# Forget-gate decay of a three-group attention layer: projected with an earlier unit, and summed in token layout

**Profiler page.** The page is one execution under the profiler, slowest core; times in us unless marked ns, Lnnn a source line. Parts: engine busy times, 40 slices in busy tenths (PEclk is TensorE's granted clock), DMA queues, the critical chain, the costliest instruction groups (busy, mean ns, idle before and its releaser), DMA issues.

```text
span 397.4 us, 6170 instructions; the slowest of 8 cores (392.9 to 397.4 us)
## 1 busy us (share of the span) xinstructions
PE 375.3 (94%) x2106; PEld 316.9 (80%) x2106; DVE 259.9 (65%) x482; ACT 259.9 (65%) x515; POOL 126.5 (32%) x154
## 2 busy tenths in 40 slices
PE   8999979999999999999879999999999698979996
PEld 5778857788888999999757778887888597869884
DVE  3545448655568587668974746496668767874683
ACT  4665798655458665755993655595657867667771
POOL 0111110202311255154332232234215335347273
PEclk9999999999999999999989999999999989989999
DMA  7999585220014510003604407151365443427341
GB/s 184 281 312 283 156 265 133 106 55 27 27 28 134 134 29 0 2 2 74 195 3 130 126 9 238 29 158 56 106 190 185 152 149 114 167 86 229 88 155 54
DMA packets 23918, 48.21 MB, mean 121 GB/s; under 512 B 2752, under 2 KB 3264, under 8 KB 23888
## 3 DMA queue, kind: packets, MB, share of 16 engines
q1 hardware_dynamic: 23648, 47.69, 39.8%
q0 software_dynamic: 96, 0.01, 0.1%
q10 hardware_dynamic: 144, 0.13, 0.1%
HBM read 47.26 MB, written 0.56 MB: 120 GB/s over the span
## 4 chain that ended last, share of the span: by engine, by line
PE 59%; DVE 12%; DMA 12%; ACT 8%; issue 6%; POOL 0%; SPq 0%; ACTq 0%; DVEq 0%; POOLq 0%
PE ps L1297 28%; PE ps L1347 5%; PE ps L1388 4%; PE ps L1428 4%; PE ps L1397 4%; PE ps L1410 4%; PE ps L1315 4%; DMA wraw<-w_qg 4%; DMA rawkv<-xT 3%; PE ps L1332 3%; DMA wraw<-w_kv 2%; DVE wkv L1055 2%; PE ps L1360 2%; DMA rb<-decay_scratch 2%; DVE pt L1181 1%
## 5 line engine op out<-in xcount | busy, mean ns | idle before, releaser
L1297 PE MATMUL ps<-wkv,xs 128*128 128x512 f32 (+2 forms) x1002 | 227.3, 367 | 1.6 <-DVE wkv L1055 1.4
L1297 PEld LDWEIGHTS ps<-wkv,xs 128*128 128x128 f32 x1002 | 167.8, 190 | 31.4 <-DVE wkv L1055 3.1
L1055 DVE TENSOR_TENSOR wqg<-wraw,wqg 128x512 fp32r<-128x512 f32 x48 | 37.8, 787 | 11.0 <-ACT wqg L861 10.4
L763 POOL TENSOR_TENSOR kmr<-kms,mhalf 128x4 f32<-128x4 f32 x26 | 29.9, 1149 | 47.0 <-DVE kms L1070 46.6
L1347 PE MATMUL ps<-wqg,xs 128*128 128x512 f32 x144 | 42.0, 400 | 0.2 <-DVE wqg L1055 0.2
L1181 DVE TENSOR_TENSOR pt<-ps,pt 128x512 fp32r<-128x512 f32 (+1 forms) x42 | 26.6, 641 | 21.5 <-ACT pt L995 21.0
L1055 DVE TENSOR_TENSOR wkv<-wraw,wkv 128x512 fp32r<-128x512 f32 (+1 forms) x51 | 35.1, 710 | 8.4 <-ACT wkv L861 7.8
L799 POOL TENSOR_TENSOR z<-z,rb 128x1024 f32<-128x1024 f32 x8 | 17.5, 2184 | 71.2 <-DVE rb L1175 71.2
L861 ACT ACTIVATE wkv<-wraw 128x512 fp32r<-128x512 f32 (+1 forms) x57 | 34.2, 629 | 5.7 <-DMA wraw<-w_kv 5.4
L995 ACT ACTIVATE pt<-ps 128x512 fp32r<-128x512 f32 (+1 forms) x42 | 23.2, 559 | 22.4 <-PE ps L1397 22.2
L1102 DVE SCALAR_TENSOR_TENSOR kst<-ps,gain,kst 64x256 fp32r<-64x256 f32 x52 | 25.1, 483 | 16.9 <-ACT kst L946 15.7
(11 more groups left out here) (136 smaller groups left out, 535.7 us busy)
## 6 DMA issues: line engine op xcount, KB each, us to landing
wraw<-w_qg SPq DMA_DIRECT2D x48, 256.0 KB, 4.8
wraw<-w_kv SPq DMA_DIRECT2D x39, 256.0 KB, 6.0
wraw<-w_o SPq DMA_DIRECT2D x24, 256.0 KB, 3.6
rb<-decay_scratch SPq DMA_DIRECT2D x8, 512.0 KB, 5.4
rawkv<-xT SPq DMA_DIRECT2D x15, 256.0 KB, 7.1
wraw<-w_kvf SPq DMA_DIRECT2D x8, 260.0 KB, 2.7
z<-xn SPq DMA_DIRECT2D x4, 512.0 KB, 8.5
rb<-xn SPq DMA_DIRECT2D x4, 512.0 KB, 5.6
```

What stands on the lines that cost most here:

```text
L763: nc.gpsimd.tensor_tensor(kmr[:, i % 4, :], kms[:, :], mhalf[:, 0:HU], ALU.pow).then_inc(s_kmr, 1)
L1055: nc.vector.tensor_tensor(lo, shaped(chunk_raw(c), lo), hi.bitcast(F32), ALU.subtract).then_inc(s_wlo, 1)
L1297: ins = nc.tensor.matmul(ps[:, at, 0:w0], xk, wkv[:, k, w, 0:w0], **flags)
```

**Starting point.**

| what | before |
|---|---|
| median time of 2 runs | 398.48 us (398.07 to 398.89) |
| profiled execution: time; span | 399.44 us; 397.4 us (cores 392.9 to 397.4) |
| busy: PE, DVE, ACT, POOL | 375.3 (94%), 259.9 (65%), 259.9 (65%), 126.5 us (32%) |
| chain that ended last, by engine | PE 59%, DVE 12%, DMA 12%, ACT 8%, issue 6% |
| HBM | 120 GB/s over the span |

**Computes.**

```python
h = rmsnorm(x, norm_g)                       # x: (1, 1024, 1024)
proj = einsum('bsd,dp->bsp', h, w_in)        # q, k, v, gate of 3 groups, and f_logit: 8 columns, one per FoX head
...
log_f = log_sigmoid(f_logit + b_forget)      # (1024, 8)
cum = cumsum(log_f, axis=tokens)
z = q @ k.T * 64**-0.5 + cum[query] - cum[key]        # causal
p = softmax(z); o = p @ v
```

**Change tried.** The forget columns are projected with unit 1 (`FU = 1`) in place of unit 2. The logits stay in token layout, `fraw` 128x(8 heads x 8 blocks). Bias, softplus and the sums over the blocks behind run there on 128x64; the sum over later tokens inside a block is four small matmuls, with a triangle and with ones, on a high and a low part. The result is 64x128 in PSUM, gets its mask from a column, and goes to DRAM as before. The mask's DMA of a whole row falls away, three small loads become one (`consts`), and the table `AT` has new values for nearly all steps.

```diff
-FU = 2
+FU = 1
+FOX0 = 2
...
-    t = start[FU + 1]
-    at(t - 1 + AT["mask"], "mask")
-    at(t + AT["fturn"], "fturn", 0)
-    at(t + AT["fturn"] + 0.05, "fturn", 1)
-    at(t + AT["decay"], "softplus")
-    at(t + AT["decay"] + AT["decay_sum"], "decay")
+    t = start[FU + 1] + AT["softplus"]
+    at(t, "softplus")
+    at(t + AT["fsum"], "fsum")
+    at(t + AT["fsum"] + AT["fturn"], "fturn")
+    at(t + AT["fsum"] + AT["fturn"] + 0.01, "decay")
...
-        fraw = sb("fraw", [P, NB, HG])
+        fraw = sb("fraw", [P, HG, NB])
+        fhl = sb("fhl", [P, 2, 2 * HG * NB], F32R)
+        tri = sb("tri", [P, P + 2], F32R)
...
                 if kind == "decay":
-                    sp.wait_ge(s_fc, 2)
-                    sp.dma_start(decay_d, rb[0:HG, 0:SEQ]).then_inc(s_fd, 16)
+                    sp.wait_ge(s_evac, TURN["fturn",] + 1)
+                    sp.dma_start(decay_d.rearrange("h (b t) -> (h b) t", t=P), decs).then_inc(s_fd, 16)
...
-                if kind == "fturn":
-                    h = step[1]
-                    row = rb[0:HG, h * HALF:(h + 1) * HALF]
-                    act.wait_ge(s_w, len(WEIGH))
-                    act.wait_ge(s_turn, TURN[step] + 1)
-                    nc.scalar.activation(row, psT(TURN[step])[0:HG, :], ACT.Abs, bias=bf[:, 0:1]).then_inc(s_hi, 1)
                 if kind == "softplus":
 
-                    row = rb[0:HG, 0:SEQ]
-                    act.wait_ge(s_hi, SPLIT["fturn", 1] + 1)
-                    nc.scalar.activation(row, row, ACT.Exp, scale=-1.0).then_inc(s_fa, 1)
+                    act.wait_ge(s_fx, 1)
+                    nc.scalar.activation(fa, fraw[:, :, :], ACT.Abs).then_inc(s_fa, 1)
                     act.wait_ge(s_fa, 1)
-                    nc.scalar.activation(row, row, ACT.Ln, bias=1.0).then_inc(s_fa, 1)
+                    nc.scalar.activation(fa, fa, ACT.Exp, scale=-1.0).then_inc(s_fa, 1)
+                    act.wait_ge(s_fa, 2)
+                    nc.scalar.activation(fa, fa, ACT.Ln, bias=1.0).then_inc(s_fa, 1)
+                if kind == "fsum":
+                    act.wait_ge(s_fl, 6)
+                    nc.scalar.activation(fhl[:, 0, :], fboth, ACT.Copy).then_inc(s_fh, 1)
...
+                if kind == "fsum":
+
+                    dve.wait_ge(s_fa, 3)
+                    nc.vector.memset(fbehind[:, :, OWN:NB], 0.0).then_inc(s_fl, 1)
+                    nc.vector.scalar_tensor_tensor(out=fbehind[:, :, 0:OWN], in0=fraw[:, :, 1:NB], scalar=0.0, in1=fa[:, :, 1:NB],
+                                                   op0=ALU.min, op1=ALU.subtract).then_inc(s_fl, 1)
+                    nc.vector.scalar_tensor_tensor(out=fsum, in0=fraw[:, :, :], scalar=0.0, in1=fa,
+                                                   op0=ALU.min, op1=ALU.subtract).then_inc(s_fl, 1)
+                    for i, d in enumerate((1, 2, 4)):
+                        dve.wait_ge(s_fl, 3 + i)
+                        nc.vector.tensor_tensor(fbehind[:, :, 0:NB - d], fbehind[:, :, 0:NB - d], fbehind[:, :, d:NB],
+                                                ALU.add).then_inc(s_fl, 1)
+                    dve.wait_ge(s_fh, 1)
+                    nc.vector.tensor_tensor(fhl[:, 1, :], fboth, fhl[:, 0, :].bitcast(F32), ALU.subtract).then_inc(s_fo, 1)
...
-                if kind == "decay":
-
-                    row, l = rb[0:HG, 0:SEQ], z[0:HG, :]
-                    dve.wait_ge(s_fa, 2)
-                    dve.wait_ge(s_fl, 1)
-                    nc.vector.tensor_tensor(l, l, row, ALU.subtract).then_inc(s_fl, 1)
-                    dve.wait_ge(s_fl, 2)
-                    back = z[0:HG, 1:SEQ][:, ::-1]
-                    nc.vector.memset(rb[0:HG, SEQ - 1:SEQ], 0.0).then_inc(s_fc, 1)
-                    nc.vector.tensor_tensor_scan(out=rb[0:HG, 0:SEQ - 1][:, ::-1], data0=back, data1=back, initial=0.0,
-                                                 op0=ALU.add, op1=ALU.bypass).then_inc(s_fc, 1)
...
                 if kind == "fturn":
-                    h = step[1]
                     m = TURN[step]
-                    pe.wait_ge(s_kvev, EVAC["kvev", FU, 4 * h + 3] + 1)
-                    for b in range(4):
-                        ins = nc.tensor.transpose(psT(m)[0:HG, b * P:(b + 1) * P], fraw[:, 4 * h + b, :], ident[:, :])
+                    pe.wait_ge(s_fo, 1)
+                    pe.wait_ge(s_tri, 3)
+                    n = HG * NB
+                    ones = tri[:, P:P + 1].broadcast_to([P, P])
+                    for q, (v, at, right) in enumerate(((0, 0, tri[:, 0:P]), (1, 0, tri[:, 0:P]), (0, n, ones), (1, n, ones))):
+                        ins = nc.tensor.matmul(psT(m)[0:n, 0:P], fhl[:, v, at:at + n], right, start=(q == 0), stop=(q == 3))
                     ins.then_inc(s_turn, 1)
```

More of the change, by code:

```diff
@@ L82, in width @@
     return P * len(blocks(n // HU))
[L87 to L92, removed]
[15 rows of a table removed]
[L108 to L114, removed]
@@ new lines @@
+AT = {"p0": 1.223, "kv1": -0.084, "kv1b": 0.109, "bl": 0.724, "rw0": -0.447, "xk": 0.761, "x1": 0.389, "x1k": 0.986,
+      "n0": 1.26, "nk": 1.019, "nl": 0.377, "nlk": 0.238, "lead": 0.831, "k1": 0.431, "kvev": 2.319, "knorm": -0.006,
+      "kturn_stick": 1.02, "kturn": 1.284, "qg": 1.48, "qgw": 3.9, "kvw": 1.85, "qev": -3.087, "qturn": 0.896,
+      "first": 0.001, "first_2": 1.266, "span": 1.564, "span_2": 1.397, "span_3": 1.097, "span_4": 0.542,
+      "lag": -0.816, "half": 0.336, "values": 0.456, "recip": 2.327, "weigh": 1.419, "vsplit": 2.82, "gfin": -0.295,
[17 rows of a table added]
+      "rsl": 0.244, "k1b": 0.217, "wox": 0.72, "woxk": 0.495, "wok": 0.252, "wokk": -0.704, "wog": 1.121,
+      "wogk": 0.608, "wov": -0.403, "wovk": 0.215, "wor": 0.338, "work": 0.191, "wolo_x": -1.251, "wolo_k": 0.259,
+      "wolo_g": -1.118, "wolo_v": -0.214, "wolo_r": 0.28, "wo0": -0.108, "wo": 0.112, "wo_late": 3.433,
+      "wo_last": 4.404, "vl": 0.184, "vlk": 0.216, "vals": 0.455, "vstep": 0.291, "vev": 0.09, "first_4": 0.767,
+      "q1": 0.433, "pq": 0.405, "qg_2": 0.948, "kscale": 0.368, "vev_1": 0.966, "softplus": 1.679, "fsum": 0.976,
+      "fturn": 0.402}
@@ L168, in plan @@
                 if u == FU:
-                    at(t + AT["vev_2"], "vev", u, b)
+                    at(t + AT["vev_1"], "vev", u, b)
                     t -= 0.5
@@ L201, in plan @@
                 else:
-                    at((s - 0.3 if u == FU else s - 0.9) if i == 0 else s - when("span", u) + 0.06, "bias", n)
+                    at((s - 0.3 if u == FOX0 else s - 0.9) if i == 0 else s - when("span", u) + 0.06, "bias", n)
                 at(s + when("recip", u), "recip", n)
@@ L270 @@
 TURN = order("kturn", "qturn", "fturn", "pturn", "gturn")
-SPLIT = order("kturn", "qturn", "fturn", "pturn")
+SPLIT = order("kturn", "qturn", "pturn")
 EVAC = order("kvev")
@@ L366, in half_blocks, with build @@
     return bl[:4] if h == 0 else bl[4:]
-def build(nc, xT, xn, own, w_kvf, w_kv, w_qg, w_o, xfirst, gains, b_forget, keymask, valid, band_bias, out):
+def build(nc, xT, xn, own, w_kvf, w_kv, w_qg, w_o, xfirst, consts, band_bias, out):
     decay_d = nc.dram_tensor("decay_scratch", (HG, SEQ), F32).ap()
@@ L398, in build, with fcols @@
         ident = sb("ident", [P, P])
-        fraw = sb("fraw", [P, NB, HG])
+        fraw = sb("fraw", [P, HG, NB])
+        fhl = sb("fhl", [P, 2, 2 * HG * NB], F32R)
+        tri = sb("tri", [P, P + 2], F32R)
         x0 = sb("x0", [P, KT + 2 * P])
         gcol = x0[:, 0:KT]
-        gain = sb("gain", [P, 4])
-        okc = sb("okc", [P, NB])
-        bf = sb("bf", [HG, 1])
+        def fcols(i):
+            return x0[:, KT + i * HG * NB:KT + (i + 1) * HG * NB].rearrange("p (h b) -> p h b", b=NB)
+        fsum, fbehind, fa = fcols(0), fcols(1), fcols(2)
+        fboth = x0[:, KT:KT + 2 * HG * NB]
+        decs = x0[0:HG * NB, KT + P:KT + 2 * P]
+        cst = sb("cst", [P, 4 + NB + HG + 1])
+        gain, okc, bfb, unseen = cst[:, 0:4], cst[:, 4:4 + NB], cst[:, 4 + NB:4 + NB + HG], cst[0:HG * NB, 4 + NB + HG:]
         rs = sb("rs", [P, NB])
@@ L428, in of_v @@
             return rawkv[:, vslot(u, b0):vslot(u, b1), :].rearrange("p a c -> p (a c)")
-        maskrow = of_v(FU + 1, 4, NB)[0:HG, :]
         late_bias = of_v(LU - 1, 0, NB)[:, 0:(HU - 1) * BANDW].rearrange("p (i c) -> p i c", i=HU - 1)
@@ L489, in build @@
         s_qn = sem("s_qn")
-        s_mask = sem("s_mask")
+        s_fx = sem("s_fx")
         s_fa = sem("s_fa")
         s_fl = sem("s_fl")
-        s_fc = sem("s_fc")
+        s_fh = sem("s_fh")
+        s_fo = sem("s_fo")
+        s_tri = sem("s_tri")
         s_fd = sem("s_fd")
@@ L680, in _ @@
                     sp.dma_start(rowbuf[b % 2], xn[b]).then_inc(s_row[b % 2], 16)
[L681 to L684, removed]
                 if kind == "decay":
-                    sp.wait_ge(s_fc, 2)
-                    sp.dma_start(decay_d, rb[0:HG, 0:SEQ]).then_inc(s_fd, 16)
+                    sp.wait_ge(s_evac, TURN["fturn",] + 1)
```

(78 more changed lines are left out.)

1 line of the change is left out of this document (removed), and 32 rows, old and new, of the table AT.

**Predicted.** TensorE was taken to bound the kernel, busy for 94% of the span; removing 4.1 us of idle time and 1.3 us of clock loss gave 398.5 - 5.4 = 393.1 us, predicted as 393 us, range 388 to 398.5.

**Effect.** New time over old: 0.9897, so faster.

| what | before | after |
|---|---|---|
| ratio of times, first chip (95% interval) | 1 | 0.9897 (0.9863 to 0.9932) |
| ratio of times, second chip (95% interval) | 1 | 0.9856 (0.9818 to 0.9895) |
| profiled execution: span | 397.4 us | 392.8 us (cores 389.2 to 392.8) |
| TensorE idle from 60 to 80 us, mean of 8 cores | 0.92 us | 2.20 us |
| TensorE idle from 120 to 180 us, mean of 8 cores | 0.08 us | 1.54 us |

The kernel became 1.03% faster: on the 398.5 us of before that is 394.4 us (393.0 to 395.8).

What follows compares the result with a forecast made beforehand.

Steps and rivals of the forecast that it cites:

- nothing is paid elsewhere: The forecast time subtracted 5.4 us at the start of the forgetting heads and added no cost in any other stretch.
- the idle time and the clock loss around 200 us: From 195 to 210 us, TensorE's 4.1 us idle and 1.3 us lost to a granted clock of 0.66 would go.
- ScalarE's decay functions caused the gap: From 198.07 us, the decay's table load and functions nearly fill ScalarE; splits of the next unit's weights, needed by TensorE, queue behind.
- the decay nevertheless stood in the way: Waits run through the decay's table load and functions, the VectorE scan (2.28 us) and DRAM, to 208 us.
- one table switch more: In the no-gain case, the earlier chain with an extra table switch stalls TensorE as long in the stick-breaking unit.
- TensorE's work stays the same: TensorE's columns were to stay the same, as the split projection merely changes unit.
- each operation shrinks: The decay chain's operations were to shrink by running on 128x64 in place of 8x1024.
- The chain: Decay table load, functions, scan and DRAM trip, to run some 45 us earlier, under stick-breaking work.
- The rival that the wait for the queries sets the gap: TensorE's wait for normalized queries on GpSimd keeps 3.6 of the 5.4 us; with stick-breaking stalls, about 398 us.

**Why the prediction was right, and where steps of it missed.**

The prediction was 393 us, between 388 and 398.5, by this sum: TensorE's 4.1 us of idleness and 1.3 us of lost clock between 195 and 210 us go, nothing is paid elsewhere. Measured were 394.4 us (1.03% less, interval 0.68 to 1.37%), and 1.44% less on a second chip. That the time came out so near is in part luck: the sum left out prices of about 2.8 us of idleness elsewhere, and a gain of 0.8 us of TensorE's work that fell away; and its cause for the gap was in the main not the right one.

The main cause of the outcome: TensorE's gap at the start of the forgetting heads is closed. Its idle time between 180 and 240 us fell from 5.20 us (mean of eight cores) to 0.56 us, and to 0.00 in a second profile on another chip; the granted clock of that stretch rose from between 0.94 and 0.97 to 1.00. Two things closed it: the decay left that place, and the rest of the change, its new order included, gave as much again. On the second chip, leaving the decay's arithmetic out of the kernel before, in its old order, gave 0.90% of the time and left 2.98 us of the idleness; the kernel after without that arithmetic stood at 1.79% less than before, with 0.00 us of it. The other 0.89% is what the rest of the change gives, prices included. Of it the traces show 2.6 us of wait for queries gone, and the logits' transposes (1.2 us of TensorE) replaced by small matmuls of 0.4 us. That the wait went through the new order is argued from the timelines and not isolated: GpSimd's two multiplications of the queries take 0.61 us each after the change, where they took 2.01 and 1.59 us, and on core 3 TensorE comes to the transposes 0.9 us after they are done, where it had waited 3.6 us.

Step by step:

- That the idle time and the clock loss around 200 us would go: right. From 195 to 210 us TensorE is full on core 3, the slowest, at a granted clock of 1.00.
- That ScalarE's decay functions caused the gap, by keeping the weight splits of the next unit waiting: this step failed. TensorE waited there for the normalized queries, 3.6 us on seven of eight cores, and for no weights. The decay's part in it was 1 us, and it came through GpSimd: beside the mask addition on VectorE, GpSimd's second multiplication of the queries took 1.59 us, and 0.61 us with the decay's arithmetic left out. The Trainium skill, "SBUF — State Buffer", section "Who interferes with whom", says that a VectorE instruction with two SBUF inputs contends with a GpSimd instruction that reads SBUF; the trace agrees, with those two durations, as the mask addition reads two inputs from SBUF.
- That the decay nevertheless stood in the way: right, but as a second wait behind the one for the queries. With the query transposes put 2.1 us later in the kernel before, the wait of 3.6 us fell to 0.6 us and the scores of the first forgetting head waited 5.0 us for queries that VectorE copied only after the decay's scan; the time was 0.24% above before. Who reads the first wait alone blames the order, and mending that wait alone gained nothing here.
- That nothing is paid elsewhere: this step failed, twice. TensorE idles 1.5 us more between 120 and 180 us; 1.2 us of it are the decay's, for keys behind its chain on ScalarE and for stick-breaking weights that GpSimd finishes late. With the arithmetic left out there, the time was 0.35% lower, a difference that is not clear of zero by its intervals. Between 60 and 80 us TensorE idles 1.3 us more, for copied keys and weight splits (2.20 us in place of 0.92). That is not the decay's: with its arithmetic left out TensorE idles 2.40 us there. The new times bring 2.71 us there to the old kernel, and the old times 1.96 us to the new one. The sum took no price, although the prediction itself named one table switch more. The Trainium skill, "ScalarE: Activation LUTs", section "What ACT_TABLE_LOAD costs", gives 1283 ns for the table load itself, whatever the set; the trace agrees with 1.28 us at each of the loads, before functions on 8x1024 and on 128x64 alike.
- That TensorE's work stays the same: missed by a small gain, the 0.8 us by which the transposes of the logits exceeded the small matmuls. This sits in TensorE's busy time, where the sum did not look.
- That each operation shrinks: right for the functions (1.06 to 0.26 us), and not enough by itself. The chain ran some 53 us earlier, and not 45. With the decay in its small form put back to the start of the forgetting heads, TensorE waited 4.4 us on every core for the copied queries.
- The rival that the wait for the queries sets the gap, so that 3.6 us stay: half right. The wait set most of the gap, and 2.6 us of it were not the decay's. But it did not stay: the rest of the change took it as well, whose times differ in nearly every step, which the sum did not treat. The new times on the old kernel made it 0.55% slower and the old times on the new one 1.65% slower: neither mixture gained.

**What to carry to other kernels.**

A gap at a stage boundary can have two waits in a row, and here the second showed only when the first was moved: leave the suspected work out of both kernels, each in its own order, to price its old place and its new one. Moving work off a boundary pays by the difference of the two prices (about 0.90 less 0.35% here, the second not clear of zero), not by the whole of the old one. Look at the whole span too, as a new order can bring idleness far from the place that it mends. And a form change in a kernel with a fixed order on every engine has to be measured with the order made for it; either half alone can look like a loss.

**What the runs showed of the hardware.**

- A VectorE operation on 8 of 128 partitions held up GpSimd as those on all 128 did: with the 8x1023 addition (1.62 us) beside it a 128x256 multiplication took 1.59 in place of 0.61 us, and one of the same size took 2.01 us beside weight splits on 128x512 (1.27 and 0.67 us).
- Few partitions saved no time: the scan of 8x1023 took 2.27 us, the stick-breaking scan of 128x896 took 2.08 us.
- A gap of TensorE can cost more than its length: the granted clock was 0.66 in the 5 us in which the gap of the kernel before ended, and 0.50 and 0.52 (1.2 GHz for nearly all of the time) in two neighbouring stretches of 5 us in the kernel before with the new times, around a wait of 5.0 us in one piece. The 1.5 us of small waits between 120 and 180 us in the changed kernel cost no clock: it stayed at 1.00 on all eight cores.
